# One transformer block: the expert stage reordered, its down projection in plain float32

## The diff under test

The order on TensorE becomes gate and up of expert e, then down of expert e - 1, and the loads stand in the same order. Chunks are 2 MB by one transfer each, with rows of 2 KB (512 columns of gate, of up, or of one half of down), in five raw slots. Gate and up chunks are cut in halves of 256 columns into four `w_hi`/`w_lo` slots; down chunks are not cut: TensorE reads them from the raw slot in float32, and their slot is free when their matmuls are done. The activations are kept in float32 in two buffers (`a_f`), by one GpSimd multiplication for two row tiles. Banks of PSUM go round in three pairs. Tokens are gathered two experts ahead and transposed in the down stage. The loops over experts are written out for every engine. The diff, cut:

```diff
-RAW, CUT = 4, 3
-CG, CD = FF // 256, D // 256
-CH = CG + CD
-TILES = 2 * CH
+RAW, CUT = 5, 4
+GC, DC = 2 * FF // 512, 2 * D // 512
+CHUNKS = E * (GC + DC)
+CUTS = 2 * E * GC
+UPS = GC
...
-        raw = [at(f"raw{i}", i * 4 * SLOT, [SLOT]) for i in range(RAW)]
-        w_hi = [at(f"w_hi{i}", (RAW + i) * 4 * SLOT, [SLOT], F32R) for i in range(CUT)]
-        w_lo = [at(f"w_lo{i}", (RAW + CUT) * 4 * SLOT + i * 2 * SLOT, [SLOT], BF16) for i in range(CUT)]
-        place = [(RAW + CUT) * 4 * SLOT + CUT * 2 * SLOT]
+        raw = [at(f"raw{i}", i * 4 * SLOT, [KD, 512]) for i in range(RAW)]
+        w_hi = [at(f"w_hi{i}", RAW * 4 * SLOT + i * 2 * SLOT, [KD, 256], F32R) for i in range(CUT)]
+        w_lo = [at(f"w_lo{i}", (RAW * 4 + CUT * 2) * SLOT + i * SLOT, [KD, 256], BF16) for i in range(CUT)]
...
-        a_hl = next_at("a_hl", [FT, 2 * CAP], F32R)
-        a_bf = next_at("a_bf", [FT, CAP], BF16)
+        a_f = [next_at(f"a_f{i}", [FT, CAP]) for i in (0, 1)]
...
+            def load(g, src):
+
+                sp.dma_start(raw[g % RAW][:], src.rearrange("(k p) n -> p k n", p=P)).then_inc(s_w[g % RAW], 16)
+
+            def load_gate_up(e, c):
+
+                q, up = c // 2, c % 2
+                load(gate_up_chunk(e) + c, (w_gate, w_up)[up][0, e, :, 512 * q:512 * q + 512])
+
+            def load_down(e, c):
+
+                j, h = c // 2, c % 2
+                load(down_chunk(e) + c, w_down[0, e, D * h:D * h + D, 512 * j:512 * j + 512])
+
+            def slot_free(g):
+
+                of_down, n = chunk_owner(g - RAW)
+                if of_down:
+                    sp.wait_ge(down_done, 2 * n + 2)
+                else:
+                    sp.wait_ge(lo_ready, 2 * n + 2)
...
+            for e in range(E + 1):
+                if e < E:
+                    for c in range(RAW if e == 0 else 0, GC):
+                        slot_free(gate_up_chunk(e) + c)
+                        load_gate_up(e, c)
+                if e:
+                    for c in range(DC):
+                        slot_free(down_chunk(e - 1) + c)
+                        load_down(e - 1, c)
...
+            def hidden(e, i):
+
+                n, q, u = UPS * e + i, i // 2, i % 2
+                fs = slice(4 * q + 2 * u, 4 * q + 2 * u + 2)
+                gate = silu[2 * (q % 2) + u]
+                pool.wait_ge(silu_ready, n + 1)
+                pool.wait_ge(sum_ready, gate_up_group(e) + 4 * q + 2 + u + 1)
+                pool.tensor_tensor(a_f[e % 2][:, fs, :], gate[:], up_s[u][:], ALU.mult).then_inc(a_pool, 1)
...
+            def cut_hi(n):
+
+                g, u = gate_up_chunk(n // (2 * GC)) + n // 2 % GC, n % 2
+                if n >= CUT:
+                    act.wait_ge(gate_up_done, n - CUT + 1)
+                act.wait_ge(s_w[g % RAW], 16 * (g // RAW + 1))
+                act.activation(w_hi[n % CUT][:], raw[g % RAW][:, :, 256 * u:256 * u + 256], ACT.Copy
+                               ).then_inc(hi_ready, 1)
...
+            def cut_lo(n):
+
+                g, u = gate_up_chunk(n // (2 * GC)) + n // 2 % GC, n % 2
+                dve.wait_ge(hi_ready, n + 1)
+                dve.tensor_tensor(w_lo[n % CUT][:], raw[g % RAW][:, :, 256 * u:256 * u + 256],
+                                  w_hi[n % CUT][:].bitcast(F32), ALU.subtract).then_inc(lo_ready, 1)
...
+            def take_yT(e, i):
+
+                b = 2 * ((down_group(e) + i) % 3)
+                if e:
                     dve.wait_ge(y_tr, 2 * e)
-                dve.wait_ge(ypart_ready, KD * e + t + 1)
-                dve.tensor_tensor(yT[:, t, :], PS[:, 4 + t % 2, 0:CAP], ypart[t % 2][:], ALU.add).then_inc(y_ready, 1)
+                dve.wait_ge(down_done, 2 * DC * e + 4 * (i // 2) + 2 + i % 2 + 1)
+                dve.tensor_copy(yT[:, 2 * i:2 * i + 2, :], PS[:, b:b + 2, 0:CAP]).then_inc(sum_ready, 1)
...
+            def bank_pair_free(g):
+
+                if g >= 3:
+                    pe.wait_ge(sum_ready, g - 2)
+
+            def gate_up(e):
+                pe.wait_ge(xl_ready, 3 * e + 3)
+                for n in range(2 * GC):
+                    i, g = 2 * GC * e + n, gate_up_group(e) + n
+                    pe.wait_ge(lo_ready, i + 1)
+                    bank_pair_free(g)
+                    hi, lo = w_hi[i % CUT], w_lo[i % CUT]
                     for t in range(2):
-                        down(e, t, ks, early=first)
-                for t in range(1, KD):
-                    if t > 1:
-                        down(e, t, range(FT))
-                    if not last and t == 1:
-                        x_transposes(e + 1, 0, first)
-                        x_transposes(e + 1, 1)
-                    if not last and t == 3:
-                        x_transposes(e + 1, 2)
+                        bank, cols = 2 * (g % 3) + t, slice(P * t, P * t + P)
+                        for k in range(KD):
+                            pe.matmul(PS[:, bank, 0:2 * CAP], hi[:, k, cols], x_hl[:, k, :],
+                                      start=k == 0, stop=False, skip_group_check=True)
+                        for k in range(KD):
+                            ins = pe.matmul(PS[:, bank, 0:CAP], lo[:, k, cols], x_bf[:, k, :],
+                                            start=False, stop=k == KD - 1, skip_group_check=True)
+                    ins.then_inc(gate_up_done, 1)
+                    if e >= 2 and n in (1, 4):
+                        y_transposes(e - 2, n == 4)
+
+            def down(e):
+                pe.wait_ge(a_pool, UPS * (e + 1))
+                for n in range(2 * DC):
+                    j, h, u = n // 4, n // 2 % 2, n % 2
+                    c, g = down_chunk(e) + n // 2, down_group(e) + 2 * j + u
+                    if u == 0:
+                        pe.wait_ge(s_w[c % RAW], 16 * (c // RAW + 1))
+                    if h == 0:
+                        bank_pair_free(g)
+                    for t in range(2):
+                        bank, at = 2 * (g % 3) + t, 256 * u + P * t
+                        for k in range(KD):
+                            ins = pe.matmul(PS[:, bank, 0:CAP], raw[c % RAW][:, k, at:at + P],
+                                            a_f[e % 2][:, 8 * h + k, :], start=h == 0 and k == 0,
+                                            stop=h == 1 and k == KD - 1, skip_group_check=True)
+                    ins.then_inc(down_done, 1)
+                    if n == 0 and e < E - 2:
+                        x_transposes(e + 2, 0)
+                        x_transposes(e + 2, 1)
+                    if n == 1 and e < E - 2:
+                        x_transposes(e + 2, 2)
+                    if n in (0, 1) and e == E - 1:
+                        y_transposes(E - 2, n)
 
             pe.wait_ge(route_ready, 4)
             for b in range(3):
-                x_transposes(0, b, True)
-            expert(0, first=True)
-            with pe.Fori(1, E - 1) as e:
-                expert(e)
-            expert(E - 1, last=True)
-            y_transposes(E - 1, 0, last=True)
+                x_transposes(0, b)
+            for e in range(E + 1):
+                if e < E:
+                    gate_up(e)
+                if e:
+                    down(e - 1)
+                else:
+                    for b in range(3):
+                        x_transposes(1, b)
+            y_transposes(E - 1, 0)
```

More of the change, by code:

```diff
@@ L67, with gate_up_chunk, down_chunk, chunk_owner @@
 FT = FF // P
-RAW, CUT = 4, 3
-CG, CD = FF // 256, D // 256
-CH = CG + CD
-TILES = 2 * CH
+RAW, CUT = 5, 4
[3 more added lines that the diff above has]
+UPS = GC
+def gate_up_chunk(e):
+    return e * (GC + DC) - (DC if e else 0)
+def down_chunk(e):
+    return gate_up_chunk(e + 1) + GC if e < E - 1 else CHUNKS - DC
+def chunk_owner(g):
+    for e in range(E):
+        if 0 <= g - gate_up_chunk(e) < GC:
+            return False, GC * e + g - gate_up_chunk(e)
+        if 0 <= g - down_chunk(e) < DC:
+            return True, DC * e + g - down_chunk(e)
+def gate_up_group(e):
+    return e * (2 * GC + DC) - (DC if e else 0)
+def down_group(e):
+    return gate_up_group(e + 1) + 2 * GC if e < E - 1 else E * (2 * GC + DC) - DC
 SMALL = 204160
@@ L217, in block_kernel @@
         x_bf = next_at("x_bf", [KD, CAP], BF16)
-        a_hl = next_at("a_hl", [FT, 2 * CAP], F32R)
-        a_bf = next_at("a_bf", [FT, CAP], BF16)
+        a_f = [next_at(f"a_f{i}", [FT, CAP]) for i in (0, 1)]
         low_sum = [next_at(f"low_sum{i}", [2, CAP]) for i in (0, 1)]
[L221 to L224, removed]
+        gate_s = [next_at(f"gate_s{i}", [2, CAP]) for i in (0, 1)]
+        up_s = [next_at(f"up_s{i}", [2, CAP]) for i in (0, 1)]
+        silu = [next_at(f"silu{i}", [2, CAP]) for i in range(4)]
         yT = next_at("yT", [KD, CAP])
@@ L304, in block_kernel @@
                              "ids_tr", "route_ready"))
[L305 to L313, removed]
+        s_w = [sem(f"s_w{i}") for i in range(RAW)]
+        s_gath, s_gathx, xg_tr, x_ready, xl_ready = (
```

(247 more changed lines are left out.)

107 lines of the change are left out of this document (11 added, 96 removed).

## What the kernel has to compute

```python
h = jnp.concatenate([meta_tokens, x])                     # 1040 rows of 1024
... # attention and pooling mixer, added to h
aff = softmax(hn @ w_router)                              # hn = rms(h), 16 experts
gates, idx = lax.top_k(aff.T, 130)
xg = hn[idx]                                              # (16, 130, 1024)
a = silu(xg @ w_gate) * (xg @ w_up)                       # w_gate, w_up (16, 1024, 2048)
y = (a @ w_down) * gates[..., None]                       # w_down (16, 2048, 1024)
h = h.at[idx].add(y)                                      # per expert
```

## Baseline

| | |
|---|---|
| median of the runs | 2248.64 us (2241.05 and 2256.24) |
| profiled execution: span | 2248.4 us |
| mean granted TensorE clock | 0.901 |
| busy: PE, PEld, DVE, ACT, POOL | 84%, 75%, 70%, 58%, 39% |
| DMA queue q1 (weights among it) | 456.35 MB, 63.3% of the 16 engines' span |
| DMA queue q0 (gather and scatter) | 29.83 MB, 6.1% |
| chain that ended last, by engine | PE 60%, POOL 14%, DVE 10%, ACT 7%, issue 7% |

### Profiler output for the unedited kernel

One profiled execution on the slowest core, in us unless ns is written; L12 is line 12 of the kernel. 1 busy time (PEld: TensorE's weight loads), 2 busy tenths in 40 slices (PEclk: granted clock), 3 DMA queues, 4 the chain that ended last, 5 costly groups with the idle time before them and its releaser, 6 DMA issues.

```text
span 2248.4 us, 40140 instructions
## 1 busy us (share of the span) xinstructions
PE 1885.2 (84%) x15654; PEld 1678.8 (75%) x15654; DVE 1582.2 (70%) x1750; ACT 1306.8 (58%) x1752; POOL 866.6 (39%) x594
## 2 busy tenths in 40 slices
PE   5998789996990489889889898898988989889885
PEld 4797667765540389789789797887978979889784
DVE  4149968886639688678677776776866768667672
ACT  4136667775221267567576675765756657567572
POOL 1056610000210365364472553725527346264370
PEclk7999989997895699999998898998989989899897
DMA  5112564411441499899898898988989889889793
GB/s 173 29 41 89 133 154 86 81 54 38 161 168 60 132 305 329 275 289 313 267 332 256 274 310 254 327 263 274 311 254 300 287 263 322 256 273 310 243 291 89
DMA packets 442755, 487.07 MB, mean 217 GB/s; under 512 B 12368, under 2 KB 424656, under 8 KB 442496
## 3 DMA queue, kind: packets, MB, share of 16 engines
q1 hardware_dynamic: 433600, 456.35, 63.3%
q0 software_dynamic: 9088, 29.83, 6.1%
HBM read 456.31 MB, written 34.01 MB: 218 GB/s over the span
## 4 chain that ended last, share of the span: by engine, by line
PE 60%; POOL 14%; DVE 10%; ACT 7%; issue 7%; DMA 1%; POOLq 0%; DVEq 0%; ACTq 0%; SPq 0%
PE PS L1563 14%; PE PS L1584 12%; PE PS L1566 7%; PE PS L1587 6%; POOL a_hl L619 5%; PE PS L1372 3%; PE PS L1505 3%; POOL act_f L616 3%; ACT w_hi L873 3%; PE PS L1348 2%; PE PS L1333 2%; POOL sums L596 2%; PE PS L1424 2%; POOL a_bf L617 2%; PE PS L1404 2%
## 5 line engine op out<-in xcount | busy, mean ns | idle before, releaser
L1212 DVE TENSOR_TENSOR w_lo<-raw,w_hi 128x2048 bf16<-128x2048 f32 x384 | 893.1, 2326 | 149.2 <-ACT w_hi L873 141.6
L873 ACT ACTIVATE w_hi<-raw 128x2048 fp32r<-128x2048 f32 x384 | 732.1, 1907 | 2.4 <-issue 2.4
L1563 PE MATMUL PS<-x_hl,w_hi 128*128 128x260 f32 x4096 | 617.2, 293 | 2.0 <-DVE x_bf L1254 1.3
L1563 PEld LDWEIGHTS PS<-x_hl,w_hi 128*128 128x128 f32 x4096 | 521.2, 189 | 7.1 <-DVE gu L1225 3.0
L1584 PE MATMUL PS<-a_hl,w_hi 128*128 128x260 f32 x2048 | 330.2, 320 | 114.8 <-POOL a_hl L619 106.4
L1584 PEld LDWEIGHTS PS<-a_hl,w_hi 128*128 128x128 f32 x2048 | 299.1, 220 | 118.4 <-issue 117.0
L1566 PE MATMUL PS<-x_bf,w_lo 128*128 128x130 bf16 x4096 | 328.7, 222 | 0.0
L616 POOL TENSOR_TENSOR act_f<-silu,gu 128x260 f32<-128x260 f32 x112 | 141.3, 1262 | 389.3 <-ACT silu L890 389.3
L619 POOL TENSOR_TENSOR a_hl<-act_f,a_hl 128x260 fp32r<-128x260 f32 x112 | 268.7, 2399 | 14.2 <-ACT a_hl L897 12.0
L1566 PEld LDWEIGHTS PS<-x_bf,w_lo 128*128 128x128 bf16 x4096 | 238.5, 98 | 26.0
L901 ACT ACTIVATE ypart<-PS 128x130 f32<-128x130 f32 x128 | 35.7, 279 | 266.2 <-PE PS L1587 266.2
(11 more groups left out here) (169 smaller groups left out, 2665.0 us busy)
## 6 DMA issues: line engine op xcount, KB each, us to landing
raw<-in_w_gate SPq DMA_DIRECT2D x128, 1024.0 KB, 5.7
raw<-in_w_up SPq DMA_DIRECT2D x128, 1024.0 KB, 8.2
raw<-in_w_down SPq DMA_DIRECT2D x128, 1024.0 KB, 7.4
stk<-parts POOLq DMA_DIRECT2D x24, 520.0 KB, 9.3
w_raw<-in_w_in SPq DMA_DIRECT2D x12, 512.0 KB, 4.4
parts<-stage SPq DMA_DIRECT2D x16, 346.0 KB, 2.9
w_out_r<-in_w_out SPq DMA_DIRECT2D x2, 2048.0 KB, 17.7
sums<-out_half SPq DMA_DIRECT2D x16, 256.0 KB, 2.0
```

Of the source, the lines that this page charges most:

```text
L873: act.activation(w_hi[c % CUT][:, 2048 * h:2048 * h + 2048], raw[c % RAW][:, 2048 * h:2048 * h + 2048], ACT.Copy).then_inc(hi_ready, 1)
L1212: dve.tensor_tensor(w_lo[c % CUT][:, cols], raw[c % RAW][:, cols], w_hi[c % CUT][:, cols].bitcast(F32), ALU.subtract).then_inc(lo_ready, 1)
L1563: pe.matmul(PS[:, bank, 0:2 * CAP], hi[:, k, f * P:(f + 1) * P], x_hl[:, k, :], start=k == 0, stop=False, skip_group_check=True)
```

## Measured

New time over old: 1.1043, so slower.

The changed kernel takes 2488.18 us (median of 2486.95 and 2489.4) against 2248.64: a ratio of 1.1043, interval 1.0992 to 1.1093 (the two medians alone give 1.1065). It is 240 us slower, where 2130 us, some 120 us faster, had been forecast. The profiled execution spans 2487.6 us.

The account below looks back on a forecast made before the run. TensorE and its waits were taken to bound, transfers close behind: 81.4 us plus 3 us gives 84.4 against 92.2 per expert, 7.8 less sixteen times, 125 us, so 2124; predicted 2130 us, allowing for one more down stage draining, range 2085 to 2210.

Parts of the forecast that it names:

- The wait for GpSimd's split (7.36 us) leaves the path: Start of the down projection: TensorE's 7.36 us wait for GpSimd's split of the activations goes, a gate-and-up stage lying between.
- The cuts on ScalarE and VectorE fall by a third: Weight cutting on ScalarE and VectorE, which keep pace with gate and up before the change: a third of the cuts go.
- TensorE's own work is 81.4 us for an expert: TensorE's sum per expert: gate and up 47.7 us, plain float32 down 30 us, some 32 transposes 3.7 us.
- The transfers would need 76.8 us for an expert, just under TensorE's sum: Weight loads: 26.3 MB per expert at 342 GB/s take 76.8 us, so slots will bind at times.
- I add 3 us for waits and leftover clock loss, an estimate.: Per expert, 3 us added to TensorE's 81.4 us, giving 84.4 us against 92.2.
- The strongest way to slower: Down chunks hold slots until TensorE finishes; transfers stand still 18 us per down stage: expert 95 us, kernel about 2293; slower: 0.05.

## Looking back

### Why the prediction was wrong

The main cause of the slowdown is a blocked queue: ScalarE takes its work in order, and the change has it cut weights of the next expert (write their rounded copies, `w_hi`) before it empties PSUM and copies the tokens that TensorE needs now. Those weights were not there yet; the load of the second chunk could not even be issued before TensorE had finished the first down chunk. This idles TensorE for 7.9 us and about 15 us in 14 experts, 328 us in all. With the last four cuts of each expert's gate and up merely moved behind the token copies, the kernel took 2099.38 us: 389 us less than the change, 6.8% less than the kernel before. The Trainium skill says in "PSUM — Partial Sum Buffer", section "Engine vs sequencer instructions", that the queues of ScalarE, VectorE and GpSimd are strict FIFO. The trace agrees, with 11.68 and 19.34 us in which ScalarE did nothing before a cut while work for TensorE stood behind it.

Point by point:

- *The wait for GpSimd's split (7.36 us) leaves the path.* Right: after the change no wait for the activations is left on TensorE. But no other wait that the new order could make was looked for.
- *The cuts on ScalarE and VectorE fall by a third.* Right: 256 instead of 384, and ScalarE is busy for 41% of the span instead of 58%. It is the less loaded ScalarE that stops TensorE, by the order of its work.
- *TensorE's own work is 81.4 us for an expert* (47.7 gate and up, 30 down, 3.7 transposes). Right: with the cuts moved an expert takes 81.50 us, and TensorE is busy all the time. Two sizes inside the sum were off and nearly cancel: down takes 29.0 us (256 records, 0.113 us apart) where 30 stood, and the transposes the remaining 4.8 us where 3.7 stood. So the dearer arithmetic is no reason for the slowdown.
- *The transfers would need 76.8 us for an expert, just under TensorE's sum.* Not what bound: with only a quarter of each chunk loaded the kernel took 2308.72 us, 179 us less than the change; the order alone gave 389 us.
- *"I add 3 us for waits and leftover clock loss, an estimate."* This is the step that failed. Waits took 23 us of the traced expert (7.87 + 15.20), and TensorE's own work grew by 4.5 us at a lower clock (86.03 us against 81.50 without the waits): 109.1 us, not 84.4. The wait was not to be sized from the old rows; it was to be looked for, by following the queue of each engine over the seam between two experts and asking at each item whether what it waits for can have been issued.
- *The strongest way to slower: down chunks hold their slots, transfers stand still for 18 us, 2293 us.* This was seen, got a chance of 0.05, and was priced 195 us too low. The weights stood still for twice that: 16.8 us, and after one lone load another 17.6 us. Added to the 76.8 us of transfers these 34.4 us make 111.2 us, near the 109.1 measured. What was missing is why they last so long: each rest ends when TensorE has done a down chunk, and within them TensorE itself stands for ScalarE's queue. The slots alone cost nothing: with the cuts moved, down chunks hold them as before, the weights still stand still for 6.9 us, and TensorE never waits.

The loss needs both the late loads and the order, and taking away either is enough: a better order alone gives 2099.38 us, and a sixth raw slot in the bad order, paid for by one of the four `w_hi`/`w_lo` slots, 2102.19 us. With one `w_hi`/`w_lo` slot fewer and still five raw slots it was 2405.56 us, so the gain is mostly the raw slot's. With only the two cuts of the next expert's second chunk moved the kernel took 2245.71 us, and the wait before down stood unchanged at 109.9 us: the two waits are separate, one for each chunk.

The clock adds to it. In the 16.8 us in which TensorE ends its first wait and starts down, the granted clock is 0.72, while it is 1.00 in all stretches of an expert with the cuts moved. The first 32 records of down took 6.01 us after the wait, and 3.80 us in the kernel without it. The last 7.3 us of the second wait and the transposes behind it (1445.8 to 1454.3) are granted 0.50. The Trainium skill, "TensorE: Matmul & The Clock Gate", section "What's actually happening", gives two levels, 1.2 and 2.4 GHz. The trace agrees: 0.50 is the lower and 1.00 the higher.

In the sum: 389 us between the change and the kernel with the cuts moved, of which TensorE's two waits are 328 and the faster down records 53 (522.1 against 469.4 us busy). The experts also begin 5 us earlier (759.73 against 764.68 us), before anything that was moved; that is not explained.

### What to carry to other kernels

Work done ahead in an in-order queue must stand behind everything that another engine needs before that work's input can arrive. Where a load waits for the engine that the queue feeds, a wait of the queue on that load goes round in a circle, and here it cost TensorE some 15 us in each of 14 experts; follow it item by item before giving "waits" a lump sum. That a slot is held long, or that the transfers rest, is no cost by itself; ask who stands behind the first one that waits for it. The Trainium skill, "Perfetto Trace Analysis", section "Optimization Strategy", says that the same gap coming back on the engine that should be busy can mean that there isn't enough SBUF or PSUM for the next tile. Here one more raw slot did close it (2102.19 us), and so did the order alone, at no memory (2099.38 us): try the order first.

### What the runs showed of the hardware

- The same bytes of the load queue (456.3 MB) took 63.3% of the DMA engines' span of 2248.4 us with rows of 1 KB and 51.7% of 2487.6 us with rows of 2 KB: 1423 against 1286 us of all 16 engines, 321 and 355 GB/s. The transfers also grew from 1 MB to 2 MB, and no run separates the two. Busy windows went from 342 to 371 and 385 GB/s.
- The Trainium skill, "Perfetto Trace Analysis", sections "Engine Utilization" and "Roofline", gives about 358 GB/s as a core's share of the memory when both cores of a pair use it, and about 435 GB/s for the 16 DMA engines of one core at work alone. The trace agrees: 385 GB/s lies between them.
- A 2 MB load alone on the queue took 7.9 us, at 265 GB/s; several in flight reached 371.
- A plain float32 product of 128x128 weights with 130 columns is two records of 0.113 us at full clock, 0.227 us for the product. The split product of gate and up (one float32r and one bfloat16 matmul) takes 0.186 us (1.49 us for eight).
